# Sparse attention's value products with values stationary, two heads side by side, in a hybrid decoder layer

### What is the reference?

```python
q, kc, vc, ks, vs, kw, vw, g, qd, kd, vd, ga, gb = split(rms_norm(x) @ w_in)
for each sparse head h (64 wide), with bias(h, distance) from a table:
    o_c = softmax(q @ kc.T / 8 + bias) @ vc      # 31 summaries of 32 tokens
    o_s = softmax(q @ ks.T / 8 + bias) @ vs      # selected: here all earlier tokens
    o_w = softmax(q @ kw.T / 8 + bias) @ vw      # window of 512: here the same tokens
    y_nsa[h] = g[h,0] * o_c + g[h,1] * o_s + g[h,2] * o_w
y_dil = the dilated heads, three patterns weighed by their denominators
x = x + rms_norm((sigmoid(ga) * (y_nsa @ w_a) + sigmoid(gb) * (y_dil @ w_b)) @ w_out)
```

### What does the change do?

For the sparse units, a block of values (128 keys by 64) is stationary and the transposed probabilities move. The matmuls of the two heads of a pair alternate and write to the two halves of the partitions (0 to 63 and 64 to 127) of one PSUM bank, the selected branch to bank 6 and the window branch to bank 7. When all four query blocks of a branch are done, ScalarE copies the bank to SBUF (`take_oT`), TensorE turns it back with four transposes into the same bank (`turn_back`), and VectorE scales it (`take_branch`), with one addition by GpSimd in place of two or more. ScalarE copies the transposes of each pair's second sparse unit out of PSUM (`take_second_pT`), VectorE those of the first. Sparse units have four buffers for probabilities and four for their transposes; dense and compressed units keep two of each. The order of a head's five units is changed. The loops of TensorE and VectorE go by pairs, for all 60 units: TensorE does the scores of a pair, then the values of the pair three before it, then the transposes of the pair two before it; VectorE does the biases of two units, then the copies of the transposes of two earlier ones. The output copies of the dense units stand one unit later in ScalarE's order, and the sums of the compressed units lie in `f_c` with a semaphore of their own.

The core of the diff (left out: buffers of maxima and denominators, semaphores, the compressed units' factors, and constants that count semaphores):

```diff
-        return [[full("s", 3)], [full("w", 3)], [full("s", 1), full("w", 1)],
-                [full("s", 0), full("s", 2)], [full("w", 2), full("w", 0)]]
+        return [[full("s", 3)], [full("s", 0), full("s", 2)], [full("s", 1), full("w", 1)],
+                [full("w", 3)], [full("w", 0), full("w", 2)]]
...
+    oT_sb = at("oT_sb", R + 36 * K, [2, S])
+    p_n = at("p_n", R + 56 * K, [4, S])
+    pT_x = at("pT_x", R + 64 * K, [2, S])
...
+    def p_of(u):
+        return p_sb[:, u % 2, :] if u < N0 else p_n[:, u % 4, :]
+
+    def pT_of(u):
+        return pT_sb[:, u % 2, :] if u < N0 or u % 4 < 2 else pT_x[:, u % 2, :]
+
+    def pT_event(u):
+
+        if u < N0:
+            return pT_ready, u + 1
+        return (pTb_ready if u % 2 else pT_ready), (0 if u % 2 else N0) + (u - N0) // 2 + 1
+
+    def wait_pT_free(engine, u):
+
+        if 2 <= u < N0 + 2:
+            engine.wait_ge(pv_done, u - 1)
+        elif u >= N0 + 4:
+            engine.wait_ge(pv_done, u - 3)
...
             def exps(u):
                 act.wait_ge(s_biased, u + 1)
-                if u >= 2:
+                if 2 <= u < N0:
                     act.wait_ge(pT_done, u - 1)
-                if NDU <= u - 2 < N0:
-                    act.wait_ge(pT_ready, u - 1)
+                elif u >= N0 + 4:
+                    act.wait_ge(pT_done, u - 3)
+                if NDU + 2 <= u < N0:
+                    act.wait_ge(c_summed, u - 1 - NDU)
...
+            def take_second_pT(u):
+
+                act.wait_ge(pT_done, u + 1)
+                wait_pT_free(act, u)
+                act.activation(pT_of(u), ps[:, 4 + u % 2, :], ACT.Copy).then_inc(pTb_ready, 1)
+
+            def take_oT(j, b):
+
+                act.wait_ge(pv_done, 2 * ((W_DONE if b else S_DONE) + 5 * j) + 2)
+                if j:
+                    act.wait_ge(oR_done, 2 * j - 1 + b)
+                act.activation(oT_sb[:, b, :], ps[:, 6 + b, :], ACT.Copy).then_inc(oT_ready, 1)
...
-            for u in range(NU):
-                exps(u)
+            for u in range(NU + 8):
+                for b, done in ((0, S_DONE), (1, W_DONE)):
+                    j, rest = divmod(u // 2 - done - 4, 5)
+                    if u % 2 == 0 and rest == 0 and 0 <= j < HPG:
+                        take_oT(j, b)
+                if u < NU:
+                    exps(u)
+                if u % 2 == 0 and N0 <= u - 3 < NU:
+                    take_second_pT(u - 3)
...
+            def take_branch(j, b):
+
+                f = f_nsa[:, b, :]
+                at_d = 16 * (j % 2) + 8 * b
+                dve.wait_ge(oR_done, 2 * j + b + 1)
+                chain(dve.reciprocal(f, stat_d[:, at_d:at_d + 8]))
+                f2 = f.rearrange("p (t h) -> p t h", h=2)
+                chain(dve.tensor_tensor(f2, f2, gates[:, :, j::HPG, 1 + b], ALU.mult))
+                if j:
+                    dve.wait_ge(branch_added, 2 * (j - 1) + b + 1)
+                dve.tensor_tensor(heads2(o_tmp[:, b, :]), heads2(ps[:, 6 + b, :]),
                                   f.unsqueeze(2).broadcast_to([P, 8, HD]), ALU.mult).then_inc(o_nsa_read, 1)
+
...
-            for u in range(2, NU + 5):
-                if u == NDU:
-                    dve.wait_ge(gates_ready, 1)
-                if u == N0:
-                    dve.wait_ge(bias_n_loaded, 16)
-                if NDU <= u - 4 < N0:
-                    cmp_out(u - 4 - NDU)
-                if 4 <= u < NU:
-                    add_bias(u)
-                if NDU <= u - 2 < N0:
-                    cmp_sums(u - 2 - NDU)
-                if 2 <= u < NU + 2:
-                    take_pT(u - 2)
-                if NDU <= u - 2 < N0:
-                    cmp_factors(u - 2 - NDU)
-                if u == 10:
+            for pair in range(1, NP + 4):
+                for b, done in ((0, S_DONE), (1, W_DONE)):
+                    j, rest = divmod(pair - done - 4, 5)
+                    if rest == 0 and 0 <= j < HPG:
+                        take_branch(j, b)
+                if pair == 1:
+                    take_pT(0)
+                    take_pT(1)
+                for u in (2 * pair + 2, 2 * pair + 3):
+                    if NDU <= u - 2 < N0:
+                        cmp_sums(u - 2 - NDU)
+                    if u == N0:
+                        dve.wait_ge(bias_n_loaded, 16)
+                    if u < NU:
+                        add_bias(u)
+                if C0 <= pair - 2 < P0:
+                    for half in range(2):
+                        cmp_out(2 * (pair - 2) + half - NDU)
+                if C0 <= pair - 1 < P0:
+                    for half in range(2):
+                        cmp_factors(2 * (pair - 1) + half - NDU)
+                for u in (2 * pair - 2, 2 * pair - 1):
+                    if pair > 1 and (u < N0 or u % 2 == 0 and u < NU):
+                        take_pT(u)
...
+            def values_turned(pair):
+
+                u = 2 * pair
+                j, q = divmod(pair - P0, 5)
+                pe.wait_ge(*pT_event(u))
+                pe.wait_ge(*pT_event(u + 1))
+                if pair == P0:
+                    pe.wait_ge(yc_ready, NT)
+                if j and q == 0:
+                    pe.wait_ge(o_nsa_read, 2 * j - 1)
+                if j and q == 2:
+                    pe.wait_ge(o_nsa_read, 2 * j)
+                x = 0
+                for i, (kind, _, t, keys) in enumerate(ALL[u]):
+                    v = [operands(ALL[u + half][i])[2] for half in range(2)]
+                    for k in range(len(keys)):
+                        for half in range(2):
+                            e = pe.matmul(ps[half * HD:half * HD + HD, 6 + (kind == "w"), t * P:t * P + P], v[half][k],
+                                          pT_of(u + half)[:, x * P:x * P + P],
+                                          start=(k == 0), stop=(k == len(keys) - 1), skip_group_check=True)
+                        x += 1
+                e.then_inc(pv_done, 2)
+
+            def turn_back(j, b):
+
+                pe.wait_ge(oT_ready, 2 * j + b + 1)
+                for t in range(NT):
+                    e = pe.transpose(ps[:, 6 + b, t * P:t * P + P], oT_sb[:, b, t * P:t * P + P], ident[:, :])
+                e.then_inc(oR_done, 1)
+
+            def values_of(pair):
+                if pair >= P0:
+                    values_turned(pair)
+                elif pair >= 0:
+                    values(2 * pair)
+                    values(2 * pair + 1)
...
-            for i in range(3, NU):
-                if i == NDU:
+            transposes(0)
+            small_gates(range(3, 5))
+            transposes(1)
+            small_gates(range(5, KD))
+
+            for pair in range(1, NP):
+                if pair + 1 == C0:
                     pe.wait_ge(kc_ready, 1)
                     pe.wait_ge(cmp_loaded, 16 * NSA_H)
                     pe.wait_ge(gates_ready, 1)
-                if i >= 4 and i % 2 == 0:
-                    scores(i)
-                attend(i)
+                if pair + 1 < NP:
+                    scores(2 * pair + 2)
+                values_of(pair - 2)
+                if pair > 1:
+                    transposes(2 * pair - 2)
+                    transposes(2 * pair - 1)
+                for b, done in ((0, S_DONE), (1, W_DONE)):
+                    j, rest = divmod(pair - done - 3, 5)
+                    if rest == 0 and 0 <= j < HPG - 1:
+                        turn_back(j, b)
+
+            def last_pair():
+                values_of(NP - 2)
+                transposes(NU - 2)
+                transposes(NU - 1)

             pe.wait_ge(s_biased, NU - 2)
-            gate_step(0, {2: lambda: attend(NU), 5: lambda: attend(NU + 1)})
-            attend(NU + 2)
+            gate_step(0, {2: last_pair, 4: lambda: turn_back(HPG - 1, 0), 6: lambda: values_of(NP - 1)})
             pe.wait_ge(s_biased, NU)
-            pe.wait_ge(pT_ready, NU)
-            for i in range(1, 4):
+            gate_step(1, {3: lambda: turn_back(HPG - 1, 1)})
+            pe.wait_ge(*pT_event(NU - 2))
+            pe.wait_ge(*pT_event(NU - 1))
+            for i in range(2, 4):
```

More of the change, by code:

```diff
@@ L163, in place @@
     kind, h, t, _ = row
[L164 to L167, removed]
+    return 16 * (h % HPG % 2) + 8 * (kind == "w") + 2 * t + h // HPG
 def layer_kernel(nc, x, g1_pre, w1_gu, w1_down, g1_post, gm_pre, w_in, pos_k, cw1_k, cw2_k,
@@ L238, in layer_kernel @@
     nm_c = at("nm_c", R + 102 * K + 768, [2, 8])
-    den_c = at("den_c", R + 102 * K + 832, [8])
     st_p = at("st_p", R + 103 * K, [4, 4, SLOTS])
@@ L281, in layer_kernel @@
     posT = small("posT", [2, 16])
-    stat_m = small("stat_m", [16])
-    stat_d = small("stat_d", [16])
+    stat_m = small("stat_m", [32])
+    stat_d = small("stat_d", [32])
     c_p = small("c_p", [4, 2, SLOTS])
@@ L343, in layer_kernel @@
     pv_done = sem("pv_done")
+    pTb_ready, oT_ready, oR_done, c_summed = sem("pTb_ready"), sem("oT_ready"), sem("oR_done"), sem("c_summed")
```

(97 more changed lines are left out.)

### What does the profiler show before the change?

The page is one execution under the profiler, slowest core; times in us unless marked ns, Lnnn a source line. Parts: engine busy times, 40 slices in busy tenths (PEclk is TensorE's granted clock), DMA queues, the critical chain, the costliest instruction groups (busy, mean ns, idle before and its releaser), DMA issues.

```text
span 1220.6 us, 15513 instructions
## 1 busy us (share of the span) xinstructions
PE 1201.0 (98%) x6046; PEld 1006.7 (82%) x6046; DVE 558.2 (46%) x848; ACT 385.8 (32%) x615; POOL 67.0 (5%) x196
## 2 busy tenths in 40 slices
PE   8999999999999999999999999999999999999997
PEld 7888888888887888998788888887888888888886
DVE  3444444432127435446787343746444444442224
ACT  5222222221116212247455323325422222221113
POOL 7100000000003100000041100000000000000000
PEclk9999999999999999999999999999999999999999
DMA  7743333232234333461200222332233332333321
GB/s 212 253 116 90 103 103 103 91 111 92 104 104 131 96 110 103 133 213 35 73 2 2 70 79 94 121 104 70 69 104 103 103 100 80 94 114 110 104 69 69
DMA packets 137903, 123.19 MB, mean 101 GB/s; under 512 B 4084, under 2 KB 125084, under 8 KB 137836
## 3 DMA queue, kind: packets, MB, share of 16 engines
q1 hardware_dynamic: 133664, 108.02, 29.4%
q0 software_dynamic: 4080, 14.50, 3.6%
q10 hardware_dynamic: 112, 0.03, 0.0%
HBM read 118.08 MB, written 8.90 MB: 104 GB/s over the span
## 4 chain that ended last, share of the span: by engine, by line
PE 94%; DVE 3%; ACT 1%; DMA 1%; issue 0%; SPq 0%; ACTq 0%; DVEq 0%
PE ps L1291 56%; PE ps L1370 18%; PE ps L1574 4%; PE ps L1475 4%; PE ps L1705 3%; PE ps L1533 2%; PE ps L1544 2%; PE ps L1689 2%; DVE x_tok L917 1%; DVE y_gained L911 1%; PE ps L1677 1%; DMA ring_raw<-in_ffn_w_gu 1%; ACT ring_hi L638 1%; PE ps L1315 0%; PE ps L1524 0%
## 5 line engine op out<-in xcount | busy, mean ns | idle before, releaser
L1291 PE MATMUL ps<-xn_hi,ring_hi 128*128 128x512 f32 x992 | 389.1, 392 | 3.1 <-DVE xn_lo L901 1.8
L1291 PE MATMUL ps<-xn_hi,ring_lo 128*128 128x512 f32 x992 | 387.1, 390 | 0.0
L1291 PE MATMUL ps<-xn_lo,ring_hi 128*128 128x512 f32 x992 | 387.0, 390 | 0.0
L876 DVE TENSOR_TENSOR ring_lo<-ring_raw,ring_hi 128x2048 fp32r<-128x2048 f32 (+1 forms) x89 | 201.7, 2268 | 252.6 <-ACT ring_hi L628 252.6
L628 ACT ACTIVATE ring_hi<-ring_raw 128x2048 fp32r<-128x2048 f32 (+1 forms) x89 | 167.9, 1888 | 253.6 <-PE ps L1370 157.6
L1291 PEld LDWEIGHTS ps<-xn_hi,ring_hi 128*128 128x128 f32 x992 | 186.7, 188 | 41.5 <-issue 2.3
L1291 PEld LDWEIGHTS ps<-xn_hi,ring_lo 128*128 128x128 f32 x992 | 186.6, 188 | 38.9
L1291 PEld LDWEIGHTS ps<-xn_lo,ring_hi 128*128 128x128 f32 x992 | 186.7, 188 | 38.0
L1370 PE MATMUL ps<-ring_hi,hT_hi 128*128 128x512 f32 x352 | 137.1, 390 | 0.0
L1370 PE MATMUL ps<-ring_hi,hT_lo 128*128 128x512 f32 x352 | 137.1, 390 | 0.0
L1370 PE MATMUL ps<-ring_lo,hT_hi 128*128 128x512 f32 x352 | 137.1, 389 | 0.0
(11 more groups left out here) (222 smaller groups left out, 1139.0 us busy)
## 6 DMA issues: line engine op xcount, KB each, us to landing
ring_raw<-in_ffn_w_gu SPq DMA_DIRECT2D x88, 512.0 KB, 5.0
ring_raw<-in_ffn_w_down SPq DMA_DIRECT2D x44, 512.0 KB, 3.9
ring_raw<-in_w_in SPq DMA_DIRECT2D x44, 512.0 KB, 4.6
ring_raw<-in_w_out SPq DMA_DIRECT2D x8, 512.0 KB, 4.2
bias_rows_sparse<-bias_by_distance POOLq DMA_DIRECT2D x1, 2560.0 KB, 15.0
x_tok<-in_x SPq DMA_DIRECT2D x4, 512.0 KB, 5.3
ring_raw<-in_cmp_w_k SPq DMA_DIRECT2D x4, 512.0 KB, 4.5
ring_raw<-in_cmp_w_v SPq DMA_DIRECT2D x4, 512.0 KB, 4.5
```

The source lines that it names most:

```text
L876: e = dve.tensor_tensor(dst, src, f32(r), ALU.subtract)
L1291: e = pe.matmul(ps[:, 2 * (slot if pair is None else pair) + c, :], part(a, slot, k * 256 + c * P, P), xn[b][:, k, :], start=(k == 0 and i ...
```

### How fast was the old version?

| | |
|---|---|
| Time, median of 3 | 1221.18 us (1220.37 to 1222.44) |
| Profiled execution: time, span | 1222.33 us, 1220.6 us |
| TensorE busy | 1201.0 us (98%) |
| VectorE busy | 558.2 us (46%) |
| ScalarE busy | 385.8 us (32%) |
| GpSimd busy | 67.0 us (5%) |
| Chain that ended last: TensorE, VectorE, ScalarE, DMA | 94%, 3%, 1%, 1% |

### What did the forecast say?

TensorE was taken to set the time in the sparse stretch and to be full in the dense one; 1221 + 22 (dense) - 12 (sparse) = 1231 us, between 1216 and 1243, with chance 0.73 of slower.

### Did it help?

Run time went up by 1.7%.

The change made the kernel slower: 1242.8 us (1240.27 to 1243.67) against 1221.18 us, a ratio of 1.0174 with a 95% interval of 1.0162 to 1.0186, or 21.6 us more.

The account below looks back on a forecast made before the run.

Parts of the forecast that it names:

- Dense stretch: Dense and compressed units: four strided rounds 4 us more each, undilated-head and compressed-block rounds some 6 us together, 22 us more.
- the ring: One strided pair's round as a closed chain of exponentials, biases, copy, values and transposes: 7.5 us, some 8 with handovers.
- Sparse stretch: Sparse units, where TensorE sets the time: 12 us saved, not 16, as ScalarE and VectorE come close to its pace.
- column halves overlap: Sparse values: two heads side by side were taken to overlap as the scores' row halves do, saving TensorE some 21 us.
- Eight outputs turned back: Sparse units: TensorE pays 32 transposes of 157 ns, 5 us, to turn the outputs back.
- Waits in the sparse stretch: ScalarE's 20 copies and 8 turned outputs more, some 0.7 us each, bring it close to TensorE's pace: 12 us saved, not 16.
- the halving: Sparse values: 320 records of 135 ns, 43 us, of which overlapping heads save TensorE some 21 us.
- The strongest counter-case: Dense chain mostly hidden and costing 6 us, while the sparse units keep their full 16 us saving: 1211 us.

### Why the prediction had the direction and the cause right and the size wrong

The forecast was 1231 us, 10 more than before; measured were 1242.8, 21.6 more.

**The main cause of the outcome** is the new order of the dense and compressed units, which the column halves do not need. VectorE copies a pair's transposes behind the biases of the two later units, and TensorE does the values of two units ahead of the next transposes. With two buffers for scores and for probabilities that closes a ring over four steps and three engines, and a round of a strided pair takes 7.7 to 9.2 us instead of 3.9. With the copies ahead of the biases again and transposes and values unit by unit, for these units only, the kernel took 1215.11 us instead of 1242.8; with VectorE's order alone changed back 1219.34, with TensorE's alone 1225.82.

**Dense stretch, the step that was mis-sized first.** The prediction added eight exponentials, biases, a copy, values and transposes to 8 us a round and 22 us in all. The trace of after shows the same ring in the same order, but the stretch from the first gate product to the first sparse values grew by 30 us, from 47.9 to 77.9. What the sum left out is the clock: it priced TensorE's records from rows at full clock (2.4 GHz), but while it waits for the ring the granted clock falls (0.76 from 580 to 587 us, with 4.2 of 7 us busy), and the sixteen value records of the ring take 3.0 to 3.6 us instead of 2.05. With the waits filled with matmuls that nobody reads the clock stayed at 1.00, a strided round took 7.7 us, about the 8 forecast, the stretch was 7.2 us shorter than after the change, and the kernel took 1236.4 us, 6.4 less. The Trainium skill ("TensorE: Matmul & The Clock Gate", Part 1: The HAM clock gate) says that the throttle is the resting state and that activity releases it; both traces agree, 0.83 in the waiting stretch and 1.00 with it filled. Some 2 us more are no loss: 16 score records of sparse units (120 before, 104 after in the later stretch; 20.4 and 18.2 us) are done ahead of the first sparse values now. So of the 30 us about 7 are the clock, 2 are moved, and about 21 are the ring itself, for which 22 were forecast.

**Sparse stretch, the second size.** The prediction was right that column halves overlap: the two heads' sixteen records take 1.02 to 1.09 us, and 1.9 us when both go to one half. The rows did not yet show it: the scores that the prediction went by (24 records of 642 ns in 6.8 us, or 283 ns each) overlap hardly more than plain value records of before, which take 276 ns each and follow each other at 135. The Trainium skill ("TensorEngine Tiling (Array Packing)", Key Properties) says that tiles run independently and in parallel; the measured factor is 1.9 / 1.05 = 1.8. But the forecast halved 43 us, from busy time divided by count, 135 ns a record, taken as the pace. That counts the end of a group's last records, which overlaps with the next group. In the chain of waits of before (start us, us, what) eight records of a sparse unit take 0.84 to 0.89 us:

```profile
638.61 1.06 PE ps L1533 x4
639.67 0.59 PE ps L1544 x4
640.26 0.84 PE ps L1574 x8
641.10 0.44 PE ps L1544 x4
641.54 0.89 PE ps L1574 x8
```

That is about 1.76 us a pair and 35 us in all, of which 20 x (1.76 - 1.05) = 14 us are saved, not 21. Eight outputs turned back at 0.44 us cost 3.5 us, not 5.

**Waits in the sparse stretch.** Of the 16 us that the prediction counted there it gave up 4, because the copies added to ScalarE would bring it close to TensorE's new pace; that was about right. With the sizes above 10.5 us are left, and waits of TensorE take 4.5 of them. TensorE is busy for 79.30 of 79.30 us in the kernel before, and for 66.85 of 70.50 us after the change. The windows of before and then of after (us, busy PE, PEld, DVE, ACT, POOL, granted clock, DMA share, GB/s):

```profile
602.70:682.00 79.30, 79.30 (x609) 66.15 (x610) 58.33 (x200) 40.07 (x125) 19.57 (x36) 1.00 0.01 2
```

```profile
631.50:702.00 70.50, 66.85 (x620) 49.22 (x621) 46.74 (x163) 47.04 (x140) 16.03 (x21) 1.00 0.01 2
```

TensorE's waits of after, 632 to 745 us (us, times, longest):

```profile
PE ps L1629 <- issue: 2.4, 5, 1.3
PE ps L1322 <- DVE ring_lo L911: 1.1, 1, 1.1
PE ps L1629 <- DVE pT_x L1141: 0.7, 1, 0.7
...
PE ps L1629 <- ACT pT_sb L812: 0.3, 1, 0.3
```

Seven of them, 3.4 us, stand before sparse values (L1629). Each ends 0.10 to 0.15 us after ScalarE's copy of the transposes of the pair's second unit (L812), also where the view names VectorE or nothing (issue); in ScalarE's order this copy stands behind the exponential of a later unit. The longest, 1.3 us, lies in the first gate step: the copy from ScalarE's timeline, and the values from the chain:

```profile
689.70 0.57 ACT L812 ACTIVATE pT_x<-ps 128x512 f32<-128x512 f32 x1
```

```profile
690.38 1.09 PE ps L1629 x16
```

Before the wait of 0.7 us, which ends at 655.93, the exponential itself came late: its biases stand in VectorE's order behind nine small steps for the weights of the dilated heads (650.8 to 652.5 us) and a branch's scaling. The eighth wait, 1.1 us, is that of the third gate step, whose weights follow in VectorE's order behind the last branch. These causes are read from the order in the trace; no run moved those instructions. So 14 - 3.5 - 4.5 + 2 (the moved scores) make 8 us; the stretch is 7.6 us shorter, where 12 was forecast.

**The sum.** Forecast +22 and -12; measured +30 and -8, with 1 us from the earlier start. Both errors go the same way: the clock was put at nothing and measured 7 us, and the halving was put at 21 us and measured 14. The strongest counter-case, a hidden ring that costs 6 us, was far off: the ring was the chain itself.

### What carries over to other kernels?

When a loop over units is regrouped into pairs, write down for each engine what stands ahead of what, and look for a ring that closes within one round; its length is the round, and here either order put back opened most of it. Ask for each unit kind on its own: here the sparse units, in the same order by pairs, had four buffers and no such ring, and the dense ones kept two; whether four would have opened theirs too, no run tried. Column halves of two heads are worth having where each head's values are 64 wide, with neighbours in the order alternating between halves. Price records of a pipelined engine by the chain, not by busy time over count, and where a forecast lets TensorE wait, ask whether its later work still goes at full clock.

### What did the runs show of the hardware?

- The granted clock fell to 0.76 to 0.79 from 565 to 587 us, in rounds in which TensorE waits 2.2 to 2.9 us at a time; ten fp32 matmuls put into each wait kept it at 1.00.
- Two column halves of 64 with 128 moving fp32 columns overlap to 65 ns a record (1.05 / 16); in one half a record takes 118 to 121 ns (1.89 to 1.93 us for sixteen), more than the 105 to 111 ns of a full 128 x 128 stationary block with 128 moving columns before (0.84 to 0.89 us for eight). Why a lone half is slower stays open.
- The overlap does not vanish when each head's key blocks are issued in a row: 1.12 to 1.55 us for sixteen records, against 1.9 in one half.
